# Gathering experts for tile 0 ahead of tile 1, with the top-k choices issued as per-tile jobs

## The chip, the cores and the metric

The kernel runs on one core of one Trainium2 chip. The metric is the device time of one launch in microseconds: 2239.51 us before, the median of three runs (2231.84 to 2247.47). The core has TensorE (PE, its weight loads are PEld), VectorE (DVE), ScalarE (ACT), GpSimd (POOL) and SyncE (SP), each with its own instruction stream in program order. They wait for one another on semaphores. SP issues the loads of weights, POOL the indirect loads (gathers).

## What is computed

The reference is a decoder trunk with two layers over 256 tokens of width 1024. Each layer first mixes tokens (convolution, RWKV-7 and a sparse-attention group side by side, then one output projection), then runs PEER, a product-key expert layer. Cut to what matters here:

```python
def _peer(h, wq, k1, k2, u, v):                       # 2 chunks of 128 tokens
    q = (hc @ wq).reshape(PEER_CHUNK, PEER_HEADS, PEER_QDIM)
    s1 = jnp.einsum('chd,nd->chn', q[..., :half], k1)
    s2 = jnp.einsum('chd,nd->chn', q[..., half:], k2)
    v1, i1 = lax.top_k(s1, 16); v2, i2 = lax.top_k(s2, 16)
    sc, ci = lax.top_k(v1[..., :, None] + v2[..., None, :], 16)   # of 256
    e = i1[ci // 16] * 128 + i2[ci % 16]              # 16 experts per token and head
    gw = jax.nn.softmax(sc)
    hid = einsum('chkd,cd->chk', u[e], hc)            # 16384 x 1024 float32 table u
    return einsum('chk,chkd->cd', gelu(hid) * gw, v[e])           # and v
```

Every token reads 8 heads x 16 experts = 128 rows of 4 KB from `u` and as many from `v`, in each layer.

## The kernel before

Tokens are two tiles (t = 0, 1) of 128, one token a partition. A layer has a front (all of the token mixing, the norms, the first queries) and a gather.

**The gather.** The 128 experts of a token are cut into 16 groups of 8 (`GROUP`), so a layer has 32 groups g: 0 to 15 are tile 0, 16 to 31 tile 1. Head h of tile 0 gives groups 2h and 2h+1. One gather moves one row of `u` (or of `v`) for each of 128 tokens, 512 KB. There are 8 buffers for `u` rows (`u_ring`) and 8 for `v` rows (`v_ring`), one per k in a group. POOL issues, for group g, the pairs u(g,k), v(g-1,k) for k = 0 to 7 (`gather`, L507), after copying the group's indices (`fetch_indices`, L513): the `v` rows of a group come one group after its `u` rows. u(g,k) waits until DVE has used u(g-1,k); v(g,k) until PE has used v(g-1,k).

DVE's `experts(g)` forms the dot products of the 8 `u` rows with the token (L1223), waits for ACT's gelu and multiplies by the softmax weight (L1232). ACT makes a diagonal matrix from each of the 8 factors (L785), and PE's `experts(g)` multiplies it with the `v` row into PSUM (L1716, two matmuls per row, four passes in the trace).

**The choices.** `choose(t, h)` on DVE (L1164 to L1204) reads the key scores of a head from PSUM, finds the two top-16 lists, the top 16 of their 256 sums, and writes the 16 indices; `choice_ready` then releases POOL. The key scores are two small matmuls per tile on PE (`key_scores`, L1697) after the head's query (L1689) and ACT's copy of it. For both tiles together, the orders by hand in the gather are:

- DVE, for h = 0 to 7: choose(0, h+1), experts(2h), choose(1, h), experts(2h+1), normalise.
- PE, for h = 0 to 7: experts(2h), key_scores(h+2), queries(h+3), experts(2h+1).

All 16 choices of a layer thus lie in tile 0's half; tile 1's half is a loop of experts only. Queries and scores are of both tiles at once, over alternating PSUM banks.

**The front.** SP streams weights through a ring of two 2 MB slots, and six chunks of `ada_w` (the modulation) through two early places. DVE sums a modulation chunk over its 8 row blocks (`reduce_chunk`, L844 and L846), PE finishes it (L1298, L1303). The list `SCHEDULE` at the end of the file sets the order of attention units, the triangular inverse (`level`, `join`), the recurrence (`chunk`, `update`) and the group norms, read by each of PE, DVE and ACT. After it come, in code order, the output projection of tile 0 and then tile 1 (L1665, `n` over `B_OUT`), norm 2, the transposes and the queries of head 0.

## Time and profile before

| | us |
|---|---|
| median of three runs | 2239.51 |
| lowest, highest | 2231.84, 2247.47 |
| the profiled execution's own time | 2232.37 |
| its span | 2230.6 |
| PE, DVE, ACT, POOL busy | 1727.7, 1325.4, 445.0, 1171.4 |
| second layer: from 1115.3 to | about 2221 |
| in it: first gather issued, first `u` row used | 1453.10, 1466.86 |

The profiled execution is 7.1 us below the median. The second layer is the one used for the rows below; the first has the same program. Of a timeline, each row has its start in us from the span's start, its length, engine, line, operation and in brackets how long the engine sat idle before it, and what released it.

### The profile page before, as it was taken

Reading aid. Unit: us, or ns where it says so; the run is one execution under the profiler, and the core shown is the slowest. Engines: PE = TensorE matmul, PEld = TensorE weight load, DVE = VectorE, ACT = ScalarE, POOL = GpSimd, SP = SyncE. Lnnn points to the kernel's source line nnn. Section 1 sums busy time; section 2 is a strip of 40 time slices with the busy share of each in tenths; the row PEclk is TensorE's granted clock in tenths of the full one; section 3 lists DMA queues with packets and bytes.
Section 4 is the critical chain, followed back from the end, with each engine's and each line's share of the span. In section 5 each row is a group of like instructions: output and inputs, shape, how many; then the busy total and the mean of one; then the engine's idle time right before and its main releaser. Section 6 shows DMA issues by size and latency. Waiting matters only on the chain. (4 is left out here: it accounts for less than half of the span.)

```text
span 2230.6 us, 20941 instructions
## 1 busy us (share of the span) xinstructions
PE 1727.7 (77%) x5841; PEld 917.8 (41%) x5841; DVE 1325.4 (59%) x3030; ACT 445.0 (20%) x1028; POOL 1171.4 (53%) x1196
## 2 busy tenths in 40 slices
PE   5999986788776677667779999868887666776776
PEld 3887654344322222222248876534433222222222
DVE  4945558788885444444359555577788754444443
ACT  1132231212122111111111332211222211111111
POOL 2000005777777777777520000067777777777774
PEclk9978998999999999999979799989999999999999
DMA  8650237999999999999887402479999999999997
GB/s 307 241 197 1 76 109 265 336 364 355 346 365 345 348 390 371 352 360 367 299 318 252 156 1 79 151 266 358 351 349 361 361 349 355 365 367 364 366 364 272
DMA packets 210027, 646.66 MB, mean 290 GB/s; under 512 B 19012, under 2 KB 30624, under 8 KB 209952
## 3 DMA queue, kind: packets, MB, share of 16 engines
q0 software_dynamic: 147456, 536.94, 65.1%
q1 hardware_dynamic: 62496, 108.78, 13.9%
q8 instruction: 40, 0.66, 0.1%
q14 instruction: 35, 0.29, 0.0%
HBM read 644.59 MB, written 1.05 MB: 289 GB/s over the span
## 5 line engine op out<-in xcount | busy, mean ns | idle before, releaser
L1716 PE MATMUL bank<-scratch,nsa 128*128 128x512 f32 x2048 | 1017.4, 627 | 409.9 <-DMA scratch<-in_peer_v_dram,idx_cur 349.9
L1223 DVE CUSTOM_DVE_ANT_0 scratch<-scratch,tok 128x1024 f32<-128x1024 f32 x512 | 616.4, 1224 | 501.1 <-DMA scratch<-in_peer_u_dram,idx_cur 497.3
L1716 PEld LDWEIGHTS bank<-scratch,nsa 128*128 128x128 f32 x2048 | 364.6, 195 | 1053.5 <-issue 506.6
L507 POOL DMA_INDIRECT scratch<-in_peer_v_dram,idx_cur x512 | 576.5, 1126 | 156.1 <-issue 135.1
L507 POOL DMA_INDIRECT scratch<-in_peer_u_dram,idx_cur x512 | 548.2, 1071 | 208.3 <-issue 116.0
L785 ACT ACTIVATE nsa<-ident,act_w 128x128 f32<-128x128 f32 x512 | 205.4, 401 | 1081.8 <-PE bank L1716 1054.5
L513 POOL COPY idx_cur<-idx_all 128x8 int32 (+1 forms) x64 | 20.3, 317 | 647.1 <-DVEq L1206 646.8
L1323 PE MATMUL bank<-hT,wring 128*128 128x256 f32 x640 | 144.1, 388 | 0.2 <-DMA wring<-in_w_in_dram 0.2
L1323 PEld LDWEIGHTS bank<-hT,wring 128*128 128x128 f32 x640 | 124.7, 195 | 18.9 <-issue 1.0
L1293 PE MATMUL bank<-wring,cT 128*128 128x512 f32 x72 | 40.5, 697 | 30.2 <-DMA wring<-in_ada_w_dram 30.2
L1665 PE MATMUL bank<-wring,mixT 128*128 128x512 f32 x128 | 56.3, 595 | 5.4 <-DVE mixT L1122 3.7
L1461 PE MATMUL bank<-scratch 128*128 128x128 f32 x448 | 57.3, 287 | 0.6 <-DVE scratch L1032 0.6
L1689 PE MATMUL bank<-hT,wring 128*128 128x256 f32 x256 | 56.6, 379 | 0.0
L1461 PEld LDWEIGHTS bank<-scratch 128*128 128x128 f32 x448 | 54.6, 201 | 2.4 <-issue 2.4
L1689 PEld LDWEIGHTS bank<-hT,wring 128*128 128x128 f32 x256 | 48.1, 191 | 6.2
L692 ACT ACTIVATE tok<-bank,stat 128x128 f32<-128x128 f32 (+1 forms) x64 | 26.4, 416 | 111.7 <-DVE stat L1082 111.7
L887 DVE SCALAR_TENSOR_TENSOR conv<-conv,cols_p 128x256 f32<-128x256 f32 x120 | 47.7, 478 | 0.0
L846 DVE SCALAR_TENSOR_TENSOR tok<-scratch,cT,tok 128x512 f32<-128x512 f32 x56 | 42.1, 752 | 2.0
L779 ACT ACTIVATE gel<-hid 128x8 f32<-128x8 f32 x64 | 13.4, 209 | 147.4 <-DVE hid L1223 147.3
L1223 DVE DVE_READ_ACCUMULATOR2_ANT hid<- 128x1 f32 x512 | 42.0, 82 | 0.0
L1570 PE MATMUL bank<-nsa 64*128 64x256 f32 (+1 forms) x128 | 39.9, 393 | 0.0
L1082 DVE TENSOR_REDUCE stat<-bank 128x2 f32<-128x256 f32 (+1 forms) x32 | 17.8, 557 | 36.7 <-PE bank L1572 36.4
(314 smaller groups left out, 1574.6 us busy)
## 6 DMA issues: line engine op xcount, KB each, us to landing
wring<-in_ada_w_dram SPq DMA_DIRECT2D x24, 1024.0 KB, 7.4
scratch<-in_ada_w_dram SPq DMA_DIRECT2D x24, 1024.0 KB, 10.6
wring<-in_w_in_dram SPq DMA_DIRECT2D x20, 1024.0 KB, 7.3
wring<-in_w_out_dram SPq DMA_DIRECT2D x8, 1024.0 KB, 6.2
wring<-in_peer_wq_dram SPq DMA_DIRECT2D x8, 1024.0 KB, 6.3
scratch<-in_peer_u_dram,idx_cur POOLq DMA_INDIRECT x512, 6.2
scratch<-in_peer_v_dram,idx_cur POOLq DMA_INDIRECT x512, 6.2
scratch<-in_peer_wq_dram SPq DMA_DIRECT2D x4, 1024.0 KB, 7.1
```

The costliest lines, as they stand in the source:

```text
L507: pool.indirect_dma_start(ring[:, k, :], None, table, bass.IndirectOffsetOnAxis(ap=at, axis=0)).then_inc(landed[k], 16)
L785: act.activation(diag[k % 2], ident[:, :], ACT.Copy, scale=act_w[:, b * GROUP + k:b * GROUP + k + 1])\
L846: ins = stt(out=total, in0=weights(i, k), scalar=cT[:, k:k + 1], in1=total, op0=ALU.mult, op1=ALU.add)
L887: ins = stt(out=cval[:, i, :], in0=win, scalar=col(row), in1=cval[:, i, :], op0=ALU.mult, op1=ALU.add)
L1223: dve.tensor_tensor_reduce(out=row, in0=row, in1=tok3[:, t, :], scale=1.0, scalar=0.0, op0=ALU.mult, op1=ALU.add, accum_out=hid[:, b * GRO ...
L1293: ins = mm(to[:, :], cT[:, k:k + 1].to_broadcast([P, P]), weights(i, k), start=(k == 0), stop=False)
L1323: ins = mm(bank[n % 4][:, i * SEQ:(i + 1) * SEQ], weights(ch, k)[:, cols], hT3[:, k, :], start=(k == 0), stop=(k == KC - 1))
L1461: ins = mm(bank[b + j][:, (u % 4) * P:(u % 4 + 1) * P], lhs[:, u, :], rhs[:, u, :] if rhs is not None else ident[:, :], start=True, stop=True)
L1570: mm(bank[k % 2][:, b * n:(b + 1) * n], qT[rows, h // 2, t * P:(t + 1) * P], keys[rows, h // 4, 0:n], start=True, stop=False, skip_group_c ...
L1665: ins = mm(bank[n - B_OUT][:, :], mix3[:, k, t * P:(t + 1) * P], weights(CH_OUT + i, k), start=(k == 4), stop=(k == 3))
L1689: ins = mm(bank[2 + h % 2][:, j * SEQ + t0:j * SEQ + t1], weights(CH_PEER + h // 2, k)[:, c0:c0 + P], hT3[:, k, t0:t1], start=(k == 0), st ...
L1716: ins = mm(bank[2 * t + c][:, :], diag[k % 2], v_ring[:, k, c * 512:(c + 1) * 512], start=False, stop=False, skip_group_check=True)
```

## The change

The choices become jobs of one tile and one head, `JOBS[n]`, with a query, a score, a choice and a normalisation each for 128 tokens. One `SCHEDULE` now holds the whole layer, the gather as well, and each engine walks through it. Tile 0's output projection, norm, query and choice stand before the last attention units of tile 1; tile 1's norm stands between the groups 0 and 1. In the gather the jobs are issued as below: six of tile 0 and two of tile 1 in tile 0's half, six of tile 1 in its own.

```diff
-                    choose(0, 0)
-                    normalise(1, slice(0, 1))
-                    for h in range(PEER_HEADS):
-                        if h < PEER_HEADS - 1:
-                            choose(0, h + 1)
-                        experts(2 * h, 0, 0)
-                        choose(1, h)
-                        experts(2 * h + 1, 1, 0)
...
+                    for part, i in SCHEDULE:
...
+                        elif part == "choose":
+                            choose(i)
+                        elif part == "weights":
+                            normalise(i)
+                        elif part == "experts":
+                            experts(i)
```

```diff
-SCHEDULE += [("level", 5), ("turn", 10), ("mod", 0), ("join", 5), *turned(11), ("mod", 1), ("solve", 0),
...
+    SCHEDULE += {1: [("reduce", 4)], 3: [("reduce", 5)]}.get(_i, [])
+SCHEDULE += [("level", 5), ("turn", 10), ("mod", 4), ("join", 5), ("reduce", 6), ("solve", 0), ("attend", 11),
...
+             ("mean", 1), ("out", 0), ("reduce", 7), ("variance", 1), ("scaled", 1), ("mod", 7), ("add", 0),
+             ("norm", 0), ("attend", 13), ("columns", 0), ("turn", 13), ("query", 0), ("attend", 14), ("score", 0),
+             ("back", 0), ("choose", 0), ("turn", 14), ("attend", 15), ("weights", 0), ("turn", 15), ("query", 1),
+             ("attend", 16), ("turn", 16), ("score", 1), ("attend", 17), ("choose", 1), ("out_nsa", 1), ("out", 1),
+             ("weights", 1), ("experts", 0), ("add", 1), ("norm", 1), ("columns", 1), ("experts", 1), ("back", 1)]
+for _h in range(1, 8):
+    _n = []
+    if _h < 7:
+        _n.append(job(0, _h + 1))
+        SCHEDULE += [("query", _n[0]), ("experts", 2 * _h), ("score", _n[0]), ("choose", _n[0])]
+    else:
+        SCHEDULE += [("experts", 2 * _h)]
+    if _h >= 6:
+        _n.append(job(1, _h - 6))
+        SCHEDULE += [("query", _n[-1]), ("experts", 2 * _h + 1), ("score", _n[-1]), ("choose", _n[-1])]
+    else:
+        SCHEDULE += [("experts", 2 * _h + 1)]
+    SCHEDULE += [("weights", _m) for _m in _n]
+SCHEDULE += [("experts", 16), ("finish", 0)]
+for _g in range(17, 32):
+    if _g in (17, 19, 21, 23, 25, 27):
+        _m = job(1, (_g - 13) // 2)
+        SCHEDULE += [("query", _m), ("experts", _g), ("score", _m), ("choose", _m), ("weights", _m)]
+    else:
+        SCHEDULE += [("experts", _g)]
```

Around it: queries always use bank 7 and scores bank 6. All eight later modulation chunks go through one 2 MB buffer `side`, half by half, and are summed by DVE; the four that hold shifts and scales become columns (matmuls with one column, L1367) that are applied after the transposes, and only the two gates stay rows. The convolution's group norm moves from the tail of `SCHEDULE` up beside the projections. POOL's wait for `streamed` before its fifth gather goes, one for `y_psum` comes ahead of the first.

```diff
-EARLY = range(CH_MOD, CH_MOD + 6)
+SIDE_AFTER = {CH_IN: (0,), CH_IN + 2: (1,), CH_IN + 4: (2,), CH_CMP: (3,), CH_OUT + 1: (4, 5, 6, 7, 8)}
...
+                    pool.wait_ge(y_psum, T)
                     for g in range(2):
                         fetch_indices(g, g)
                         for k in range(GROUP):
-                            if g == 0 and k == 4:
-
-                                pool.wait_ge(streamed, B_PEER + 2)
-                                pool.sem_inc(turns["pool"], 1)
                             gather(u_rows, u_ring, u_landed, u_used, g, k, g * GROUP + k)
```

On PE, in the middle of tile 0's half, the order was as follows (L1716 are the products of experts, 16 instructions a group; L1697 key scores; L1689 queries):

```order
L1716 MATMUL bank<-scratch,nsa 128x512 x32
L1697 MATMUL bank<-conv,nsa 128x128 x4
L1689 MATMUL bank<-hT,wring 128x256 x16
L1716 MATMUL bank<-scratch,nsa 128x512 x32
L1697 MATMUL bank<-conv,nsa 128x128 x4
```

The scores of head h+2 stood behind group 2h, then two groups came (32 instructions) before the next scores. In the changed kernel (L1783 experts, L1765 scores, L1754 queries):

```order
L1754 MATMUL bank<-hT,wring 128x128 x16
L1783 MATMUL bank<-scratch,nsa 128x512 x16
L1765 MATMUL bank<-conv,side_total 128x128 x2
L1783 MATMUL bank<-scratch,nsa 128x512 x16
L1754 MATMUL bank<-hT,wring 128x128 x16
```

The scores still stand behind the group with an even number, but they are now those of the head h+1, with the query ahead of the group.

On DVE, the same place in the changed kernel (L1274 a row's dot product, L1282 the factors, L1209 to L1248 a choice):

```order
L1274 ISA scratch,nsa<-scratch,tok 128x1024
L1274 ISA nsa 128x1
L1282 TENSOR_TENSOR nsa<-nsa,wexp 128x8
L1209 MAX conv<-bank 128x8
...
L1248 TENSOR_SCALAR idx_all<-conv,stat 128x16
L1274 ISA scratch,nsa<-scratch,tok 128x1024
```

The choice that reads the scores of PE's group 2h now follows DVE's own group 2h; before, it followed DVE's group 2h+1.

## Rows read from the trace of the kernel before

**Rows 1.** the page: GB/s moved in each of 40 equal slices of the span

```profile
GB/s 307 241 197 1 76 109 265 336 364 355 346 365 345 348 390 371 352 360 367 299 318 252 156 1 79 151 266 358 351 349 361 361 349 355 365 367 364 366 364 272
```

**Rows 2.** busy time by window, both gather halves (us, engines busy, clock, DMA, GB/s)

```profile
core 0: us, PE busy (x) PEld busy (x) DVE busy (x) ACT busy (x) POOL busy (x), PEclk, DMA share, GB/s
1468.90:1861.00 392.10, 295.90 (x727) 130.04 (x727) 294.49 (x808) 80.40 (x176) 301.51 (x279) 0.96 0.95 348
1861.00:2213.00 352.00, 252.54 (x501) 88.84 (x501) 149.16 (x253) 53.33 (x140) 262.80 (x256) 0.97 0.97 363
```

**Rows 3.** the same for the front of layer 2

```profile
1115.00:1158.00 43.00, 26.86 (x82) 14.45 (x83) 21.88 (x31) 7.35 (x13) 12.46 (x48) 0.74 0.91 318
1158.00:1216.00 58.00, 58.00 (x259) 50.38 (x260) 50.01 (x106) 6.16 (x11) 0.00 (x0) 0.96 0.70 251
1216.00:1287.00 71.00, 67.19 (x385) 58.25 (x385) 38.91 (x70) 21.89 (x45) 0.00 (x0) 0.78 0.51 172
1287.00:1357.00 70.00, 67.71 (x479) 55.11 (x478) 39.53 (x88) 24.09 (x75) 0.00 (x0) 0.98 0.00 1
1357.00:1467.00 110.00, 96.17 (x486) 61.69 (x485) 62.88 (x154) 26.27 (x50) 7.93 (x10) 0.97 0.43 154
```

**Rows 4.** timeline of POOL, handover between two groups

```profile
1636.55 1.21 POOL L507 DMA_INDIRECT scratch<-in_peer_v_dram,idx_cur  x1 [0.31 <-issue]
...
1638.93 1.38 POOL L507 DMA_INDIRECT scratch<-in_peer_u_dram,idx_cur  x1 [0.97 <-POOL idx_cur L513]
...
1662.85 0.96 POOL L507 DMA_INDIRECT scratch<-in_peer_u_dram,idx_cur  x1 [0.97 <-PE bank L1716]
```

**Rows 5.** timeline of PE, the same place

```profile
1642.17 1.96 PE L1716 MATMUL bank<-scratch,nsa 128*128 128x512 f32 x4 [0.56 <-DMA scratch<-in_peer_v_dram,idx_cur]
1643.96 1.05 PE L1697 MATMUL bank<-conv,nsa 128*128 128x128 f32 x8
```

**Rows 6.** timeline of DVE, the same place

```profile
1640.80 1.23 DVE L1223 CUSTOM_DVE_ANT_0 scratch<-scratch,tok 128x1024 f32<-128x1024 f32 x1 [1.32 <-DMA scratch<-in_peer_u_dram,idx_cur]
...
1645.13 0.30 DVE L1164 MAX8 work<-bank 128x8 f32<-128x128 f32 x1 [1.78 <-PE bank L1697]
...
1654.88 1.23 DVE L1223 CUSTOM_DVE_ANT_0 scratch<-scratch,tok 128x1024 f32<-128x1024 f32 x1 [0.19 <-DVE idx_all L1204]
```

**Rows 7.** who waited for the key scores (total us, times, longest)

```profile
DVE work L1164 <- PE bank L1697: 26.9, 12, 4.3
```

**Rows 8.** timelines of DVE and POOL, the gather's start

```profile
1466.86 1.23 DVE L1223 CUSTOM_DVE_ANT_0 scratch<-scratch,tok 128x1024 f32<-128x1024 f32 x1 [0.19 <-DVE idx_all L1204]
...
1468.91 1.16 POOL L507 DMA_INDIRECT scratch<-in_peer_u_dram,idx_cur  x1 [5.92 <-DVE hid L1223]
```

**Rows 9.** the gathers' line: time from issue to landing

```profile
DMA to landing us min/median/max: 4.2/6.2/7.9
```

**Rows 10.** timelines of PE and DVE, norm 2 of tile 1

```profile
1440.47 1.09 PE L1281 MATMUL bank<-ident,tok 128*128 128x128 f32 x8 [2.39 <-DVE tok L833]
...
1441.60 0.69 DVE L837 COPY hT<-bank 128x512 f32<-128x512 f32 x1 [1.19 <-PE bank L1281]
```

**Rows 11.** timeline of DVE, a modulation sum, and a level of the inverse

```profile
1247.62 0.48 DVE L844 TENSOR_SCALAR mixT<-scratch,cT 128x512 f32<-128x512 f32 x1
1248.14 5.47 DVE L846 SCALAR_TENSOR_TENSOR mixT<-scratch,cT,mixT 128x512 f32<-128x512 f32 x7
...
1308.86 0.17 DVE L1072 RECIPROCAL stat<-stat 128x2 f32<-128x2 f32 x1 [0.88 <-ACT tok L692]
```

**Rows 12.** timeline of SP, the query weights

```profile
1426.58 8.88 SPq L410 DMA_DIRECT2D wring<-in_peer_wq_dram  x4
```

**Rows 13.** timeline of PE, output projections

```profile
1409.11 17.43 PE L1665 MATMUL bank<-wring,mixT 128*128 128x512 f32 x40 [1.83 <-DVE mixT L1122]
```

**Rows 14.** timeline of PE, its first expert rows

```profile
1477.16 3.60 PE L1716 MATMUL bank<-scratch,nsa 128*128 128x512 f32 x4 [13.70 <-ACT nsa L785]
1481.67 1.95 PE L1716 MATMUL bank<-scratch,nsa 128*128 128x512 f32 x4 [0.91 <-DMA scratch<-in_peer_v_dram,idx_cur]
```

More of the change, by code:

```diff
@@ new lines, in h1_columns @@
+                    def h1_columns(half):
+                        act.wait_ge(affine_ready, half + 1)
+                        act.wait_ge(hT_psum, 2 * T)
+                        for k in (4 * half, 4 * half + 1):
+                            ins = act.activation(hT4[:, :, k, :], by_tile(bank[4 + k // 2], k % 2),
+                                                 ACT.Identity, scale=affine[:, k + 8:k + 9], bias=affine[:, k:k + 1])
+                            if k % 2 == 0:
+                                s.did(ins)
+                        ins.then_inc(hT_ready, 1)
@@ L1159, in _, with add @@
-                    hT_copies(1, 1)
+                    def add(t):
+                        for i in range(2):
+                            cols = slice(i * 512, (i + 1) * 512)
+                            dve.wait_ge(streamed, B_OUT + 2 * t + i + 1)
+                            part = work[:, 1536 * i:1536 * i + 512]
+                            s.then(tt(part, bank[OUT_BANK[t] + i][:, :], gate2[:, 0, cols], ALU.mult))
+                            tt(x3[:, t, cols], x3[:, t, cols], part, ALU.add).then_inc(x_added, 1)
@@ L1289, in modulation, with column_products @@
+                    def column_products(to, w, c, start, stop):
+                        for q in range(4):
+                            ins = mm(to[:, q:q + 1], w[:, q * P:(q + 1) * P], c, start=start, stop=stop,
+                                     skip_group_check=True)
+                        return ins
+                    def modulation(i, to):
                         j = CHUNKS[i][1]
-                        if 0 in ks:
+                        if i < CH_IN:
                             chunk_wait(pe, i)
-                        for k in ks:
-                            ins = mm(to[:, :], cT[:, k:k + 1].to_broadcast([P, P]), weights(i, k),
-                                     start=(k == 0), stop=False)
@@ L1295, in modulation @@
-                        if ks and K_PE - 1 not in ks:
+                            mm(to[:, 0:4], zero_b[:, :], zero_b[:, 0:4], start=True, stop=False, skip_group_check=True)
+                            for k in range(K_PE):
+                                column_products(to, weights(i, k), cT[:, k:k + 1], False, False)
+                        pe.wait_ge(w_reduced, nth_reduced(i))
+                        total = chunk_total(i)
+                        if j not in (4, 5, 10, 11):
+                            column_products(to, total, ones[:, :], i >= CH_IN, True)\
+                                .then_inc(streamed if i < CH_IN else mod_psum, 1)
@@ L1376, in _ @@
                     ins.then_inc(streamed, 1)
+                    pe.wait_ge(copied, B_CMP)
+                    for n in (2, 3):
+                        modulation(CH_MOD + n, bank[MOD_BANK[n]])
                     pe.wait_ge(bonus_in, 2)
@@ new lines, in score @@
+                    def score(n):
+                        pe.wait_ge(q_ready, n + 1)
+                        if n == 0:
+                            pe.wait_ge(gn_inv, T + 1)
+                        else:
+                            pe.wait_ge(picked, n)
+                        for i in range(2):
+                            ins = mm(bank[6][:, i * P:(i + 1) * P], peer_q[n % 2][:, i, :], peer_kT[:, i, :],
+                                     start=True, stop=True)
+                        ins.then_inc(keys_scored, 1)
@@ L1755, in _ @@
-                    sum_done(0)
-                    pe.wait_ge(copied, N_COPIED)
-                    sum_from_zero(1)
-                    with pe.Fori(TG, NG) as g:
-                        experts(g, 1)
-                    sum_done(1)
+                        elif part == "out_nsa":
+                            out_products(i, 0)
+                        elif part == "out":
+                            out_products(i, 1)
+                        elif part == "keys":
+                            key_transposes()
+                        elif part == "norm":
+                            transposes_h(1, i)
+                        elif part == "back":
+                            transposes_back(i)
+                        elif part == "query":
+                            query(i)
+                        elif part == "score":
+                            score(i)
+                        elif part == "experts":
+                            experts(i)
```

936 lines of the change are left out of this document (489 added, 447 removed).

## The prediction

> **What bounds the kernel now.** I first read the slices of the page [rows 1]. The rate of the DMA engines falls to about nothing in two places, the fronts of the two layers, and stands near 350 GB/s for the rest. In the windows of the second layer's gather [rows 2] the DMA share is 0.95 and 0.97, while DVE is busy 294 of 392 us and 149 of 352: the gather is bound by the transfers, in both halves. In the front [rows 3] PE is busy 58.00 of 58 us, 67 of 71 and 68 of 70, then 96 of 110, and the transfers wait for it. So two numbers decide: how long the front lasts, and whether the gather still keeps the transfers busy.
>
> What keeps them busy is seen at a handover [rows 4 to 6]. POOL issues the last `v` gather of group g at 1636.55 and the first `u` gather of the group after next at 1638.93; 23.92 us later comes the next such place (1662.85), which is one group. At that moment DVE is one group ahead of PE: it ends the `u` rows of group g+1 at 1642.03, and PE ends the `v` rows of group g at about 1644.1, because the `v` rows are gathered a group late. The scores follow on PE, and the choice starts at 1645.13, after a wait of 1.78 us. Over the run 12 such waits sum to 26.9 us [rows 7]. The choice lasts to the next row's start at 1654.88, 9.75 us. The `u` buffers forgive that: the first row is needed 2.05 us before POOL's issue [rows 8], thus by 1660.8, which is 18.8 us after DVE's last row, and only 11.5 are spent.
>
> **The gather after the change.** The choice now stands on DVE behind its own group 2h, but the scores it reads still stand on PE behind the products of group 2h. PE ends those a whole group later than DVE. The wait becomes 1.78 + 23.9 = 25.7 us. During it POOL can finish u(2h+1) and v(2h), and then it stops: u(2h+2,0) needs DVE to use a row of group 2h+1, which is queued behind the choice.
>
> The price, worked from one handover [rows 4 to 6, 8] with the last `v` issue at 1636.55 as the fixed point: scores done and choice begun 1645.13, less 0.5 (one tile's scores are half of the 1.05 [rows 5]), choice 9.75, then 2.05 to POOL: 1656.4 instead of 1638.93, or 17.5 us. Up to 2.0 of these come back, since a gather into an empty queue lands after 4.2 us and one in the crowd after 6.2 [rows 9]. So 15.5 to 17.5; I take the middle, **16.5 us a choice**. The transfers were at 0.95 before, so there is nothing with which to catch up.
>
> How many: jobs 0 and 1 are chosen in the front. The other 14 are in the gather, six of tile 0, two of tile 1 in its half and six in tile 1's half, and each stands directly behind its own group. 14 x 16.5 = **+231 us a layer**.
>
> Further terms, each for a layer:
> - Tile 1's norm between groups 0 and 1. PE's transposes stand behind its group 0, and DVE's scaling out of PSUM behind them, ahead of DVE's group 1: the same stall without the choice. The last `v` issue to the end of the products is 7.6 us [rows 4, 5], transposes 1.09, scaling between the 0.69 of one copy and twice that [rows 10], 2.05 to POOL, less the 2.4 that pass anyway: 9 to 10, less up to 2. **+8.5**.
> - Normalisations. Eight of them now stand between a choice and the next group; three instructions of the size of L1072's 0.17 us [rows 11] and their gaps are 0.6. **+5**.
> - Query weights. Before, they were issued from 1426.58 [rows 12], in the idle part of the front. Now three chunks of 2.1 MB wait for tile 1's output projection, which ends as the gather starts; at 363 GB/s [rows 2] 6.3 MB are 17.3 us, a little of it in idle time. **+15**, between 0 and 17.
> - Pace. Tile 0's half ran at 348 GB/s and tile 1's at 363, which is 16 us. Half the choices and half of the query work leave it. **-12**, between -16 and 0.
>
> **The front after the change.** I walked the new order with the durations of the trace [rows 3, 6, 10, 11, 13].
> - Up to the projections, 43 us [rows 3], mostly transfers (share 0.91): the norm no longer waits for shift and scale. -4, between -6 and 0.
> - To the end of the pair products, 129 us: the two sums of the convolution's norm and two modulations come in (+5), four modulations go (-11), and the one `side` buffer makes PE wait for a load and a sum of 6.0 us [rows 11] (+6). Zero, between -6 and +8.
> - The levels of the inverse, 70 us: two sums of 6.0 us stand on DVE inside a chain where DVE waits 0.88 us [rows 11] for ACT at that place. +10, and -2 for cheaper modulations.
> - The last 110 us. PE is busy 96 of them [rows 3], so overlap can win 14 at most before work leaves. The new chain: recurrence with units 11 and 12, 28; output projection of tile 0 with norm and the last modulation sum, 21 (16 passes are 7.0 us, 40 are 17.43 [rows 13]); residual, norm, transposes, scaling 10; query and scores 7; choice 9.75; attention units 15 and 16, 8.5; second choice 9.75. Sum 94, so -16; tile 1's projection, 14 us on PE, falls beside DVE's group 0.
>
> Together **-12**, of which I keep **-7.5**, since each of the added sums may hold a load or ACT besides; between -30 and +20.
>
> **The sum.** A layer: 231 + 8.5 + 5 + 15 - 12 - 7.5 = +240. Twice: +480. On the profiled execution's own 2232.4 us that is 2712. This execution was 7 below the median of the runs shown, and I say **2715**. A check on the size: DVE may spend 18.8 us between its last row and the next and will spend 25.7 + 9.75, which is 16.6 too much.
>
> **The rivals.**
> *The buffers absorb the wait.* Sixteen gathers are issued between DVE's last row and POOL's stop. If the scores were ready within 18.8 - 9.75 = 9 us of DVE's last row, a choice would cost the transfers nothing. Then a layer is -7.5 + 15 + 5 - 12 + 8.5 = +9, or +0.5 if the norm's stall is absorbed too, and the time 2233 to 2250: no slower than before, and 2200 if the front reaches its good bound. For it speaks that 16 choices a layer cost nothing now. Against it: the decisive point is whether PE is a group behind, and it is, at the handover and in each of the 12 waits [rows 5, 7]. 5%.
>
> *POOL makes up part of it.* After a stall POOL can issue a gather each 1.27 us (0.96 and a gap of 0.31 [rows 4]), against 1.48 on average (23.92 us for 16 is 1.50 at the handover; 744 us for the 504 of the two halves [rows 2] are 1.48). Were the transfers to follow, 32 gathers would win back 6.7 us between two choices. A stall would be 9.8, and the time 2232 + 2 x (137 + 9) = 2524. Against: a DMA share of 0.97. 7%.
>
> *PE stays at half clock.* After 13.70 us of idling the first expert row took PE 3.60 us and the next 1.95 [rows 14], the ratio of 1.2 to 2.4 GHz. In the new gather PE idles some 17 us at each choice. If it then kept to 3.60 for the group behind it, 8 rows would take 28.8 us where 8 pairs of gathers bring them in 23.6, and the last would end about 6.2 late: 28 x 6.2 = +174, or 2886; at half clock throughout, 2 x 32 x 5.2 = +333, or 3045. Against it: the second row was already fast [rows 14], at the duty that the rows have. 6%.
> The Trainium skill (TensorE: Matmul & The Clock Gate, section "Loop structure matters more than you think") says of a loop with a "long DMA wait between every matmul" that "PE goes cold". By that rule, taken to the letter, the time would be this rival's; by the trace [rows 14] a single slow row is hidden, as the next rows catch up, and it is 2712.
>
> *The change does less than it says* does not arise: the two orders show each choice behind its group.
>
> **How the numbers follow.** Forecast 82%, rivals 5, 7 and 6. For the forecast's own range, stalls at 14.5 and at 18.5 give 2656 and 2768, and the front at its bounds 2667 and 2767; with the weights and the pace, 2620 to 2800 holds nearly all of it, and so about 8 in 10 of everything. A measurement of this kernel tells about 1% from no change. Only the first rival is not slower: it is split evenly between within 1% and faster by more. Slower 0.95, same 0.03, faster 0.02.
>
> **What would show it.** The first instruction of a choice (L1209) waits for PE's scores (L1765) 28 times, near 25 us each, some 700 us in all. POOL sits idle ahead of its first `u` gather (L508) about 16 us, 28 times, released by DVE. In the slices the DMA share falls to about 0.75 over the gather, evenly over both halves, as each has eight or six stalls. PE's rows keep 1.95 us but for the first. DVE's group 0 starts some 344 us into a layer, not 352. I am wrong if the waits for scores are short; if they are long and the time is not, the transfers had a reserve that the rows hide.

## The result, and the profile after

| | before | after |
|---|---|---|
| median, four runs each (us) | 2235.68 | 2840.36 |
| lowest, highest | 2228.09, 2247.47 | 2831.51, 2846.42 |
| the profiled execution's own time | 2232.37 | 2846.42 |
| its span | 2230.6 | 2844.7 |

The ratio is 1.270, with a 95% interval of 1.263 to 1.276. The forecast was 2715 us in a range of 2620 to 2800: the sign and the 28 stalls came out as forecast, the size did not. On the profiled executions the change is +614 us where the sum said +480.

The page of the changed kernel, DMA share (tenths) and rate in 40 slices of the span, stands beside [rows 1]:

```profile
DMA  7531287777746666676785213877766566766667
GB/s 263 163 138 67 89 305 259 259 265 271 264 149 247 254 246 251 243 259 251 288 294 176 85 60 127 308 268 263 260 250 237 184 253 233 252 253 249 245 254 283
```

The two troughs of the fronts are where they were. What was a plateau of 350 GB/s is now one of 250, over the whole of both gathers. The busy time by window of the second layer's gather (tile 0's half, tile 1's half) answers to [rows 2]; its columns are the same:

```profile
1768.90:2282.80 513.90, 281.49 (x752) 121.36 (x750) 221.13 (x543) 77.76 (x174) 281.25 (x256) 0.83 0.70 256
2282.80:2786.60 503.80, 274.00 (x736) 117.85 (x735) 214.47 (x525) 71.16 (x163) 281.17 (x255) 0.85 0.69 250
```

No engine is busy for more than 56% of it, and the DMA share is 0.70. Everybody waits. One period of it, at the choice behind group 4. First POOL's timeline:

```profile
1860.48 0.93 POOL L508 DMA_INDIRECT scratch<-in_peer_v_dram,nsa  x1 [0.30 <-issue]
1879.48 1.15 POOL L514 COPY nsa<-idx_all 128x8 int32 x1 [18.06 <-DVEq L1251]
1881.60 0.98 POOL L508 DMA_INDIRECT scratch<-in_peer_u_dram,nsa  x1 [0.97 <-POOL nsa L514]
1882.88 1.95 POOL L508 DMA_INDIRECT scratch<-in_peer_v_dram,nsa  x1 [0.30 <-DVE nsa L1274]
1885.14 1.98 POOL L508 DMA_INDIRECT scratch<-in_peer_u_dram,nsa  x1 [0.30 <-issue]
1887.42 1.99 POOL L508 DMA_INDIRECT scratch<-in_peer_v_dram,nsa  x1 [0.30 <-issue]
1889.72 0.94 POOL L508 DMA_INDIRECT scratch<-in_peer_u_dram,nsa  x1 [0.30 <-issue]
```

Then PE's, which does the scores at the end of its group and then idles:

```profile
1868.98 0.61 PE L1765 MATMUL bank<-conv,side_total 128*128 128x128 f32 x4
1889.65 6.63 PE L1783 MATMUL bank<-scratch,nsa 128*128 128x512 f32 x8 [20.07 <-ACT nsa L782]
1896.92 1.96 PE L1783 MATMUL bank<-scratch,nsa 128*128 128x512 f32 x4 [0.64 <-DMA scratch<-in_peer_v_dram,nsa]
```

And DVE's, with the choice from 1869.62 to 1879.2 and then its rows end to end:

```profile
1869.62 0.30 DVE L1209 MAX8 conv<-bank 128x8 f32<-128x128 f32 x1 [16.65 <-PE bank L1765]
...
1879.36 1.23 DVE L1274 CUSTOM_DVE_ANT_0 scratch<-scratch,tok 128x1024 f32<-128x1024 f32 x1 [0.19 <-DVE idx_all L1248]
1880.51 0.08 DVE L1274 DVE_READ_ACCUMULATOR2_ANT nsa<- 128x1 f32 x1
1880.51 1.22 DVE L1274 CUSTOM_DVE_ANT_0 scratch<-scratch,tok 128x1024 f32<-128x1024 f32 x1
```

The chain is the forecast one: last `v` issue, PE's products, scores, choice, DVE's first row, POOL. It lasts 21.1 us from `v` issue to `u` issue, where [rows 4] had 2.38. Who waited, over the whole run (total us, times, longest):

```profile
POOL nsa L514 <- DVEq L1251: 841.7, 14, 312.1
DVE conv L1209 <- PE bank L1765: 543.5, 32, 23.4
POOL scratch L508 <- DVE nsa L1274: 405.6, 23, 22.8
DVE nsa L1282 <- ACT nsa L776: 182.5, 64, 8.2
```

[rows 7] had 26.9 us in the place of the 543.5. One thing in POOL's rows was not forecast: three of the first four gathers behind the stall take 1.95 to 1.99 us each instead of 0.94.

A measure that the rest of this document uses is the time from POOL's first `u` gather of group 1 to that of group 31, read from POOL's timeline in each layer. It leaves out the front.

| kernel | median us | ratio to before | groups 1 to 31, layer 1 / 2 | layer 2: 1 to 16 / 16 to 31 | gathers of 1.9 us or more, of 1024 |
|---|---|---|---|---|---|
| before | 2235.7 | | 705.1 / 705.6 | 359.2 / 346.4 | 68 |
| after | 2840.4 | 1.270 | 1016.0 / 1017.8 | 513.9 / 503.9 | 109 |
| e1 scores ahead | 2414.9 | 1.084 | 803.5 / 802.9 | 396.9 / 406.0 | 109 |
| e3 scores late, in before | 2481.8 | 1.114 | 832.2 / 831.7 | 482.2 / 349.4 | 84 |
| e5 half rows | 2662.2 | 1.195 | 929.6 / 927.2 | 474.3 / 452.9 | 0 |
| e6 e1, norm in steps | 2381.8 | 1.068 | 790.5 / 788.1 | 381.0 / 407.1 | 96 |
| e7 e1, weights later | 2305.9 | 1.035 | 746.4 / 749.2 | 388.6 / 360.7 | 106 |
| e8 all apart | 2277.8 | 1.022 | 743.6 / 735.8 | 370.2 / 365.6 | 139 |
| e9 e8, quarter query weights | 2269.2 | 1.020 | 723.3 / 732.0 | 367.7 / 364.3 | 130 |
| e10 best order | 2275.4 | 1.018 | 734.0 / 741.1 | 375.9 / 365.2 | 105 |
| e11 one-input rows | 2655.7 | 1.189 | 924.0 / 922.5 | 471.7 / 450.8 | 0 |
| e12 the same, in before | 2067.2 | 0.926 | 626.5 / 626.0 | 313.6 / 312.3 | 1 |
| e13 e10, token in PSUM | 2162.9 | 0.971 | 678.0 / 679.1 | 347.0 / 332.1 | 0 |
| e14 e13, query ahead | 2091.2 | 0.937 | 641.6 / 644.1 | 331.1 / 313.1 | 0 |

The ratios are to the runs of the kernel before on the same chip, whose median lay between 2225 and 2240 us.

### The profile page after: what moved, and what is told of

The parts are those of the page before. It is cut to its first block and busy times, and to the rows that moved or that the text cites. A ratio compares the mean times of both kernels' runs of the same rounds, so it can differ in the third digit from the quotient of the medians.

```text
span 2844.7 us, 21589 instructions
## 1 busy us (share of the span) xinstructions
PE 1781.6 (63%) x6365; PEld 993.8 (35%) x6365; DVE 1331.4 (47%) x3144; ACT 478.8 (17%) x1112; POOL 1215.3 (43%) x1196
## 3 DMA queue, kind: packets, MB, share of 16 engines
HBM read 642.51 MB, written 1.05 MB: 226 GB/s over the span
## 5 line engine op out<-in xcount | busy, mean ns | idle before, releaser
L1783 PE MATMUL bank<-scratch,nsa 128*128 128x512 f32 x2048 | 1055.0, 647 | 940.7 <-ACT nsa L782 633.5
L1783 PEld LDWEIGHTS bank<-scratch,nsa 128*128 128x128 f32 x2048 | 376.9, 201 | 1583.1 <-ACT nsa L782 978.4
L508 POOL DMA_INDIRECT scratch<-in_peer_u_dram,nsa x512 | 572.2, 1118 | 583.4 <-DVE nsa L1274 405.0
L1274 DVE CUSTOM_DVE_ANT_0 scratch<-scratch,tok 128x1024 f32<-128x1024 f32 x512 | 609.8, 1224 | 399.3 <-DMA scratch<-in_peer_u_dram,nsa 395.6
L508 POOL DMA_INDIRECT scratch<-in_peer_v_dram,nsa x512 | 587.7, 1148 | 156.2 <-issue 147.0
L514 POOL COPY nsa<-idx_all 128x8 int32 (+1 forms) x64 | 26.4, 412 | 841.9 <-DVEq L1251 841.7
L782 ACT ACTIVATE nsa<-ident,nsa 128x128 f32<-128x128 f32 x512 | 199.3, 400 | 907.9 <-PE bank L1783 885.4
L1209 DVE MAX8 conv<-bank 128x8 f32<-128x128 f32 x64 | 18.5, 290 | 543.5 <-PE bank L1765 543.5
L1413 PE MATMUL bank<-hT,wring 128*128 128x256 f32 x640 | 145.0, 389 | 2.1 <-DMA wring<-in_w_in_dram 2.0
L1282 DVE TENSOR_TENSOR nsa<-nsa,wexp 128x8 f32<-128x8 f32 x64 | 10.7, 167 | 182.5 <-ACT nsa L776 182.5
L897 DVE SCALAR_TENSOR_TENSOR side_total<-side,stat,side_total 128x512 f32<-128x512 f32 x112 | 84.2, 752 | 6.2 <-DMA side<-in_ada_w_dram 0.6
L776 ACT ACTIVATE nsa<-nsa 128x8 f32<-128x8 f32 x64 | 13.1, 205 | 376.0 <-DVE nsa L1274 376.0
L1754 PEld LDWEIGHTS bank<-hT,wring 128*128 128x128 f32 x512 | 59.5, 192 | 6.7 <-issue 6.7
L1754 PE MATMUL bank<-hT,wring 128*128 128x128 f32 x512 | 59.8, 275 | 0.0
```

The source lines that it names most:

```text
L508: pool.indirect_dma_start(ring[:, k, :], None, table, bass.IndirectOffsetOnAxis(ap=at, axis=0)).then_inc(landed[k], 16)
L514: pool.tensor_copy(idx_cur[:, b * GROUP:(b + 1) * GROUP], idx_all[:, bass.ds(g * GROUP, GROUP)]).then_inc(idx_ready, 1)
L782: act.activation(diag[k % 2], ident[:, :], ACT.Copy, scale=act_w[:, b * GROUP + k:b * GROUP + k + 1])\
L897: ins = stt(out=total, in0=weights(i, k), scalar=cT[:, k:k + 1], in1=total, op0=ALU.mult, op1=ALU.add)
L1274: dve.tensor_tensor_reduce(out=row, in0=row, in1=tok3[:, t, :], scale=1.0, scalar=0.0, op0=ALU.mult, op1=ALU.add, accum_out=hid[:, b * GRO ...
L1413: ins = mm(by_tile(bank[n % 4], i), weights(ch, k)[:, cols], hT4[:, :, k, :], start=(k == 0), stop=(k == KC - 1))
```

## The experiments

### Is it PE's lag of a group? From both sides

The theory was that the scores, which stand on PE behind the same group that the choice follows on DVE, come a group late. Taking the lag away in the changed kernel (e1; the other two places in the same way):

```diff
-        SCHEDULE += [("query", _n[0]), ("experts", 2 * _h), ("score", _n[0]), ("choose", _n[0])]
+        SCHEDULE += [("query", _n[0]), ("score", _n[0]), ("experts", 2 * _h), ("choose", _n[0])]
```

> The changed kernel with one thing altered: the scores of each of the 14 choices in the gather stand on PE ahead of the products of the group that the choice follows, no longer behind them. DVE's place of the choice is as it was. Theory (PE is a group behind DVE, so the scores come a group late): DVE ends group g when PE ends group g-1; then come only the query (3.7 us), ACT's copy and the scores (0.6), so the wait is about 5 us, and with the choice of 9.75 it is 15 us, under the 18.8 that the u buffers forgive. All 28 stalls go, each worth 20.2 us in the trace of the changed kernel: 2840 - 566 = 2275 us, between 2255 and 2300; waits of DVE for scores sum to about 150 us instead of 543; POOL has no idle stretch over 15 us but those of the norm and the front. Rival (the choice's place right behind its own group costs, whatever PE does): 28 x 9.75 us stay, and the time is about 2545. Rival (PE's half clock after idling): the rows of 3.7 us stay few either way, and would not explain more than 28 x 2 us.

Measured: 2414.9 us (1.084, 1.077 to 1.091). DVE's wait for scores fell from 543.5 us to 24.3, so the lag is gone; 425 of the 566 us went with it. Neither theory's number came out. POOL's timeline says where the rest is: tile 0's choices cost almost nothing now (from choice to choice 48.5 to 48.9 us, against 47.1 to 47.4 for two groups before), tile 1's eight cost 7 to 9 each. So it was not the choice's own 9.75 us, which both kinds have.

Putting the lag alone into the kernel before (e3):

```diff
                         experts(2 * h, 0)
-                        if h + 2 < PEER_HEADS:
-                            key_scores(h + 2)
                         if h + 3 < PEER_HEADS:
                             queries(h + 3)
                         experts(2 * h + 1, 0)
+                        if h + 2 < PEER_HEADS:
+                            key_scores(h + 2)
```

> The kernel before with one thing altered: PE does the key scores of head h+2 behind the products of group 2h+1, no longer behind those of 2h (after the queries of head h+3). Nothing else of the change is in it. Theory: six choices a layer (heads 2 to 7 of tile 0) find their scores a group late, so there are 12 stalls of about 20 us: 2236 + 240 = 2475 us, between 2440 and 2500; the wait of DVE's L1164 for PE rises from 26.9 us over 12 times to about 300. Rival (the cost of the change lies in something else that it moved, such as the norm, the weights or the per-tile queries): the time stays within 1% of 2236.

Measured: 2481.8 us (1.114, 1.104 to 1.123), against 2475 expected. The wait, in the view of who waited for whom:

```profile
DVE work L1164 <- PE bank L1697: 304.6, 12, 26.1
```

The six stalls stand in tile 0's half, which became 119.0 us longer in the first layer and 123.0 in the second, so 20.2 each (another 8.1 and 3.0 us fall into tile 1's half, where nothing was altered). In the changed kernel 311 us more stand between groups 1 and 31, of which the norm takes 18 (44.9 us between groups 1 and 2, 26.9 before); 293 / 14 is 20.9 each on average. It is not one price, though: from choice to choice POOL needs 18.7 us more than before in tile 0's half and 22.4 in tile 1's. So the lag alone, put into the kernel before, makes stalls of nearly the size that the change makes in the same half. This settles the mechanism, and that the price is near 20 and not 16.5.

### What tile 1's choices still cost in e1

DVE's timeline at one of them:

```profile
1953.56 0.17 DVE L1282 TENSOR_TENSOR nsa<-nsa,wexp 128x8 f32<-128x8 f32 x1 [6.31 <-ACT nsa L776]
1954.12 0.30 DVE L1209 MAX8 conv<-bank 128x8 f32<-128x128 f32 x1 [0.39 <-PE bank L1765]
...
1968.93 0.17 DVE L1262 TENSOR_REDUCE stat<-wexp 128x1 f32<-128x16 f32 x1 [5.26 <-ACT wexp L770]
```

The choice no longer waits, but the normalisation (L1262), which stands right behind it for tile 1 only, waits 5.26 us for ACT's exponential. ACT comes to it only behind the eight diagonals of its own group, and those go at PE's pace. It is the same lag, one engine further. With the normalisation a group later (e7; shown for tile 1's half, the two places before it likewise):

```diff
-        SCHEDULE += [("query", _m), ("score", _m), ("experts", _g), ("choose", _m), ("weights", _m)]
+        SCHEDULE += [("query", _m), ("score", _m), ("experts", _g), ("choose", _m)]
     else:
         SCHEDULE += [("experts", _g)]
+        if _g <= 28:
+            SCHEDULE += [("weights", _m)]
```

> As e1_scores_ahead, and tile 1's eight normalisations stand one group later (behind the group that follows the choice), as tile 0's always did. In the trace of e1_scores_ahead tile 0's choices cost the transfers nothing (48.1 us from choice to choice), and tile 1's about 7.4 each (54.3 us against 46.9 for two groups before); DVE waits there 5.26 us ahead of the normalisation (L1262) for ACT's exponential, which stands behind ACT's eight diagonals of its own group. Theory (that wait is a second case of the same lag: ACT, too, is a group behind DVE): the wait of DVE for L770 goes from 82.5 us to about 0, DVE spends 22.4 - 5.9 = 16.5 us between its rows, under the 18.8 allowed, and the 16 prices go: 2415 - 118 = 2297, between 2285 and 2325. Rival (tile 1's half is slow for another reason, for instance that its queries and choices are too many for PE or DVE): less than 30 us are gained.

Measured: 2305.9 us (1.035, 1.030 to 1.041), 109 less, near the 118 expected. Tile 1's half fell from 406.0 to 360.7 us. The rival falls.

### The norm, the queries and the query weights

In e6 tile 1's norm is cut into steps that follow each other across engines at least a group apart:

```diff
-             ("weights", 1), ("experts", 0), ("add", 1), ("norm", 1), ("columns", 1), ("experts", 1), ("back", 1)]
+             ("weights", 1), ("experts", 0), ("add", 1), ("square", 1), ("experts", 1), ("root", 1)]
+LATE_NORM = {3: [("scale", 1)], 5: [("columns", 1)], 7: [("back", 1)]}
```

> As e1_scores_ahead, and tile 1's norm is cut into steps that stand several groups apart: sum and square behind group 0, mean behind 1, scaling and transposes behind 3, columns behind 5, transposes back behind 7. Theory (the stall of 22 us between groups 0 and 1 is mainly DVE waiting for ACT and PE, which stand behind their own group 0; the query weights, 6.3 MB or 17 us of transfers, overlap with it): POOL's stall of 22 us goes, the weights' 15 us a layer stay, so 5 to 8 us a layer less than e1: 2262 if e1 is 2275. Rival (the weights cost nothing, as they move while POOL waits): 20 us a layer less, 2235.

Measured: 2381.8 us, 33 less than e1, nearer to the second case. The 44.9 us between groups 1 and 2 became 26.7, 18 less; the next choice, which the norm's stall had covered, now shows with 31.6 us for its group (24.7 in e1).

In e8 the queries stand a group ahead of their scores as well, and the normalisations as in e7; e9 loads one row block in four of three chunks of the query weights:

```diff
+    if _g + 1 in PLACES:
+        SCHEDULE += [("query", PLACES[_g + 1])]
     if _g in PLACES:
         SCHEDULE += [("score", PLACES[_g])]
```

> All steps of the gather that follow one another across engines stand at least a group apart: a query ahead of group g-1, its scores ahead of group g, the choice behind g, the normalisation behind g+1; tile 1's norm in steps as in e6_scores_ahead_norm_split. Theory: no stall of POOL over 5 us is left in the gather, DVE's factors no longer wait 6.3 us for ACT in the groups with a choice, and what is left over the kernel before is the query weights at the gather's start (15 us a layer) less the shorter front (6 us a layer): 2382 - 118 - 10 = 2254 us, between 2230 and 2275. Rival (the transfers don't return to their pace, since POOL's gathers are slowed wherever DVE uses rows end to end): 2290 or more.

> As e8_all_apart, but the three chunks of query weights that are loaded as the gather starts are loaded to a quarter (one row block in four; the others are left out), 1.6 MB instead of 6.3 a layer. Theory (they cost what they take of the transfers): 4.7 MB at 363 GB/s are 13 us a layer, 26 us less than e8_all_apart. Rival (they move in time that is idle for the gathers anyway, as eight gathers wait there for DVE's first row): less than 8 us in all.

Measured: e8 2277.8 us (1.022, 1.016 to 1.028), between the two figures and 24 over the theory's. e9 2269.2 (1.020, 1.015 to 1.025), 9 less than e8 and within both intervals: not the 26 of the theory, so the weights cost little when the norm's steps stand apart, and whether 9 or nothing is inconclusive. What e8 pointed to was its last column: 139 slow gathers, more than any. e10 is e8 with the queries back beside their scores:

> As e7_weights_later, with tile 1's norm in steps as in e6_scores_ahead_norm_split (the queries stay next to their scores, as in e7; only e8 moved them). The time from POOL's second group to its last was, a layer, 705 us before, 748 in e7 and 740 in e8; the norm in steps took 14 off between e1 (803) and e6 (789). Theory (e7's gain and the norm's add up, and what e8 lost in tile 1's half, 366 to 372 us against e7's 360, came from its earlier queries): 748 - 16 = 732 a layer, 2306 - 32 = 2274 us, between 2258 and 2285, so still above the kernel before by about 45, since every choice still takes DVE 16 us in one piece and its eight waiting rows then come end to end. Rival (the norm's cost and e7's don't add up, as with the 31 to 33 us that e6 showed at its first choice): 2290 or more.

Measured: 2275.4 us (1.018, 1.012 to 1.024), as expected to a microsecond, which is partly luck: the two layers took 734.0 and 741.1 us where 732 was expected. The change with the lags of the scores, the normalisations and the norm taken out is thus still 1.8% slower than the kernel before. The other half of the question was now what the slow gathers are.

### Why the price is 21: gathers that DVE slows

Half rows in the changed kernel (e5):

```diff
-                            row = u_ring[:, k, :]
-                            dve.tensor_tensor_reduce(out=row, in0=row, in1=tok3[:, t, :], scale=1.0, scalar=0.0,
+                            row = u_ring[:, k, 0:D // 2]
+                            dve.tensor_tensor_reduce(out=row, in0=row, in1=tok3[:, t, 0:D // 2], scale=1.0, scalar=0.0,
```

> The changed kernel, but DVE's dot products read 512 of a row's 1024 elements (the other half is left out), so a row takes DVE some 0.7 us instead of 1.22. In the changed kernel POOL's first five or so gathers behind each choice take 1.98 us each and the others 0.94. Theory (DVE, while it uses eight landed rows end to end, slows POOL's issuing): the burst lasts half as long, two or three gathers are slow instead of five, and a choice costs some 2.5 us less; with the shorter path from the burst to PE it may be up to 5: 2840 - 70 to 140, so 2700 to 2770 us. Rival (POOL is slow because it starts on an empty queue, or because of its own wait): still five slow gathers behind each choice, and no more than 20 us less in all.

Measured: 2662.2 us, 178 less, and not one gather of 1.9 us or more. The stall itself was as long as before (21.1 us from `v` issue to `u` issue), but the 31 gathers between two stalls took 39.9 us instead of 45.0 in tile 0's half and 46.8 in tile 1's. So the theory held in kind and was short in size: the gathers of 1.9 us or more did not become fewer, they vanished (the longest took 1.47). Worked out from the timelines of POOL and DVE with full rows (second layer; what DVE does in the first 0.94 us of a gather, for nine tenths of them or more): beside rows a gather of the changed kernel takes 1.69 us on average (100 of them), and one of the kernel before 1.61 (72). Beside DVE's other work, choices above all, it takes 0.97 (95, kernel before), and beside an idle DVE 0.94. A gather beside rows is thus often slow and not always. A row is 1.145 us from start to start, a slow gather 2.28, twice that.

Rows of the same length with one input (e11), and the same in the kernel before (e12):

```diff
-                            dve.tensor_tensor_reduce(out=row, in0=row, in1=tok3[:, t, :], scale=1.0, scalar=0.0,
-                                                     op0=ALU.mult, op1=ALU.add,
-                                                     accum_out=hid[:, b * GROUP + k:b * GROUP + k + 1])\
+                            dve.tensor_reduce(hid[:, b * GROUP + k:b * GROUP + k + 1], row, AXX, ALU.add)\
```

> The changed kernel, but DVE's dot product of a row is replaced by the plain sum of the row's 1024 elements (the product with the token is left out): one input from SBUF instead of two, and about as long (128x512 took 0.69 us in this operation, so some 1.2). In the changed kernel a gather that POOL issues while DVE uses rows end to end takes 1.69 us on average over 97 of them, others 0.94, and in the run of half rows none took 1.9 or more. Theory P (what slows POOL is DVE's second input from SBUF): no gather takes 1.9 us or more, the 31 gathers between two stalls take 40 us as with half rows instead of 45, and the time is near 2660 to 2690. Theory L (any operation of 1.15 us end to end slows it, since a gather waits twice for its end: 2.28 us is two rows): some 109 slow gathers as before, and 2840 within 1%. The Trainium skill (SBUF - State Buffer, section Who interferes with whom) says that an instruction of DVE with two SBUF inputs contends with one of GpSimd that reads SBUF; by that rule it is theory P.

> The kernel before with the same replacement: DVE's rows are plain sums (the product with the token is left out). It had 68 gathers of 1.9 us or more and a DMA share of 0.97. Theory (where no stall leaves the queue empty, slow issues are hidden, as POOL is ahead): at most 15 us less, 2210 to 2230 us, beside a kernel before of about 2226. Rival (POOL's issues set the pace of the kernel before, too): 31 gathers in 40 us would be 20.6 a group instead of 22.7 to 24, and 2 x 32 x 2 to 3 us less, so 2040 to 2100.

Measured: e11 2655.7 us, no slow gather, theory P. The rows in e11 (out, in, count; busy us, mean ns) are as long as the products were:

```profile
L1274 DVE TENSOR_REDUCE nsa<-scratch 128x1 f32<-128x1024 f32 x512 | 600.5, 1213 | 259.3 <-DMA scratch<-in_peer_u_dram,nsa 256.3 <-DVE wexp L1264 0.2
L508 POOL DMA_INDIRECT scratch<-in_peer_u_dram,nsa x512 | 481.6, 941 | 596.5 <-DVE nsa L1274 470.1 <-issue 121.6 <-PE bank L1781 2.9
```

e12 gave 2067.2 us (0.926, 0.920 to 0.931): the theory, which was mine, fell, and the rival was right. Its gather halves, beside [rows 2]:

```profile
1386.70:1700.00 313.30, 260.47 (x676) 119.99 (x676) 273.65 (x650) 72.21 (x159) 230.34 (x255) 0.98 1.01 398
1700.00:2012.00 312.00, 235.90 (x484) 81.81 (x485) 153.72 (x144) 54.57 (x139) 229.11 (x255) 1.00 1.02 403
```

Nearly every group takes 20.8 us there, which is 16 gathers at 1.24 (0.94 and 0.30) and 0.97 for the indices. That the sums pick other experts than the products would is not the reason: the first layer's choices are made from the same values as before, and it gained as much (626.5 us, 705.1 before). So the kernel before was not bound by its transfers, at a share of 0.97 and 348 to 363 GB/s: they go at 400 when POOL issues faster. Its own trace says so too. From group 16 to 31 of the second layer POOL never stands idle before a gather for longer than the usual 0.30 us, or 0.97 at the copy of the indices; the 346.4 us are 312.2 for 240 gathers at 1.24 and 15 copies at 0.97, and 33.7 by which gathers took longer than 0.94. By the page "SBUF — State Buffer" of the Trainium skill (section "Who interferes with whom") an instruction of DVE with two inputs from SBUF contends with one of GpSimd that reads SBUF; the gathers read their indices there. By that rule, the trace agrees: 68 slow gathers with two inputs, 1 with one. The runs e11 and e12 also drop the write of the row's products, so they alone don't tell the input from the output.

### A version that beats both

If the second input is the cause, the token can come from PSUM. PE's transposes already leave it in two banks, from which ACT copied it to SBUF. In e13 DVE reads the banks, and still writes the products to SBUF:

```diff
-                            dve.tensor_tensor_reduce(out=row, in0=row, in1=tok3[:, t, :], scale=1.0, scalar=0.0,
+                            dve.tensor_tensor_reduce(out=row, in0=row, in1=banks[H2_BANK[t] // 2][:, :], scale=1.0, scalar=0.0,
...
+                                pe.wait_ge(u_used, GROUP * TG + RING)
...
-Y_BANK, OUT_BANK, H2_BANK, SUM_BANK = (7, 6), (4, 0), (4, 2), (4, 0)
+Y_BANK, OUT_BANK, H2_BANK, SUM_BANK = (7, 6), (4, 0), (4, 0), (2, 4)
```

> As e10_best_order, and complete: the whole reference is computed. DVE reads the token for its dot products from the two PSUM banks in which PE's transposes leave it, no longer from the SBUF copy, so a row has one input from SBUF and one from PSUM. The sums of the experts move to banks 2, 3 (tile 0) and 4, 5 (tile 1), tile 1's transposes to banks 0, 1. Theory (DVE's second input from SBUF slowed POOL's gathers in the kernel before too: 22.7 to 24.7 us a group there, 20.8 with one-input rows, at 400 GB/s): POOL issues each 1.24 us, 20.8 us a group, no gather takes 1.9 us or more, and a layer's groups 1 to 31 take 626 to 660 us instead of 734 to 741. A choice takes DVE 16 us out of some 16.6 that are then allowed (16 gathers at 1.24, less what was 18.8 at 1.48), so up to 1.5 us may be lost at each of 28: 2275 - 173 = 2102, to 2145 with those: faster than both kernels by 4 to 6%. Rival (what matters is that a row reads two operands at all, whatever memory they are in, or rows from PSUM take longer than 1.3 us): 2230 us or more.

Measured: 2162.9 us (0.971, 0.968 to 0.974). The lines of the page:

```profile
L1283 DVE CUSTOM_DVE_ANT_0 scratch<-scratch,bank 128x1024 f32<-128x1024 f32 x512 | 605.6, 1219 | 293.8 <-DMA scratch<-in_peer_u_dram,nsa 287.5
L509 POOL DMA_INDIRECT scratch<-in_peer_u_dram,nsa x512 | 484.6, 946 | 265.6 <-DVE nsa L1283 121.8
```

No gather takes 1.9 us or more, and 313 of them beside rows take 0.94 on average; a row still takes 1.22 us and still writes its products to SBUF. So it is the second SBUF input, not the output. It missed the expected range by 18 us: at the faster pace the choices, which cost about 2 us each in e10, cost 2 to 4 (43.7 to 45.5 us for two groups, not 41.7), and a layer's first 16 (36.7 us for its group). DVE's 6.35 us of waiting for ACT, behind the copy of the query, was now worth taking out of the groups with a choice. That is e14, e8's order of queries on e13:

> As e13_token_in_psum, with each query a group ahead of its scores, as in e8_all_apart. In the trace of e13 DVE still waits 6.35 us in each group with a choice before it can form its factors, since ACT's gelu stands behind its copy of the query, which PE does only behind its group g-1; so DVE spends 18 us between its rows where 16 gathers at 1.24 us take 20.8 with the index copy, and POOL loses 3.1 to 4.1 us at most choices and 13.6 to 16 at a layer's first. Theory: the 6.35 us go, DVE spends 12 us, and no choice stalls POOL: 13 x 3 and 12 to 15 us a layer less, groups 1 to 31 in 630 to 640 us instead of 678, so 2163 - 2 x 43 = 2077, between 2065 and 2100. Rival (as between e7 and e8, where earlier queries won nothing in tile 1's half): 2150 or more; there the slowed gathers, 139 instead of 106, took the gain, and here none is slowed.

Measured: 2091.2 us (0.937, 0.933 to 0.941), near the 2077 expected: 6.3% faster than the kernel before. The 6.35 us did not go, as the expectation had it, but moved: over the run DVE's factors wait 198.9 us for ACT, 190.1 in e13, now mostly in the group ahead of the choice (5 to 7 us there). In tile 1's half the time from the start of a group's last row on DVE to the start of the next row was 18 us at a choice and 2.5 in between; now it is 14 and 8, neither of which POOL has to wait for long. Its middle stretch of the second layer's gather, by windows:

```profile
1450.00:1750.00 300.00, 251.61 (x752) 119.32 (x751) 210.71 (x546) 74.15 (x164) 210.37 (x235) 0.97 1.01 397
1750.00:2050.00 300.00, 244.85 (x659) 107.05 (x657) 199.39 (x482) 69.51 (x157) 220.46 (x245) 0.98 1.02 403
```

From group 16 to 31 a layer takes 313 us, POOL's own pace. The queries that won nothing in e8 win 72 us here; what an edit is worth depends on which limit the others have left. The token in PSUM was not tried in the kernel before, whose queries and scores use more banks.

## Why the prediction was right and wrong

- **What bounds the kernel.** Wrong. I took a DMA share of 0.95 to 0.97 [rows 2] for a limit of the transfers. e12 moved the same bytes at 400 GB/s. The limit was POOL's issuing, which DVE's rows slowed: in tile 1's half of the kernel before POOL had no idle time beyond its usual gaps.
- **The wait of a group.** Right. DVE waits 543.5 us over 32 times for scores, 18.9 us on average in each of the 28, not 25.7, because it nearly always spends another 6.3 just before, at its factors (L1282), where ACT stands behind the copy of the query. Together that is about 25.
- **The number of stalls, 14 a layer, evenly over both halves.** Right: 28 idle stretches of POOL, 17.7 to 22.2 us.
- **The price of one, 16.5.** This is the step that failed; it measured 20.9 on average, 18.7 in tile 0's half and 22.4 in tile 1's. Of my chain the part from the last `v` issue to the choice was 9.1 to 9.4 us, not 8.1, the choice 9.7, with the normalisation 10.4 in tile 1's half, and the `u` issue 2.2 later: 18.7 to 19.4 above the usual 2.38, not 17.5. From that I took off 1.0, the middle of 0 to 2.0, as given back behind the stall. In truth nothing came back: DVE uses its eight landed rows end to end, and beside those POOL often needs 2.28 us a gather. In tile 0's half the 31 gathers between two stalls take 45.0 us, as long as before; in tile 1's they take 46.8, where they had taken 43.7, and that is lost on top of the chain. Without it (e5, e11) 5 to 7 us a choice do come back, 28 times. The range had ends of 14.5 and 18.5, since I never asked what DVE's burst does to POOL, though the trace of before has such gathers, where DVE works off the rows that landed during a choice (POOL's timeline of the kernel before, just behind the handover of [rows 4]):

```profile
1655.86 1.06 POOL L507 DMA_INDIRECT scratch<-in_peer_v_dram,idx_cur  x1 [0.30 <-issue]
1657.22 1.99 POOL L507 DMA_INDIRECT scratch<-in_peer_u_dram,idx_cur  x1 [0.30 <-issue]
1659.51 1.98 POOL L507 DMA_INDIRECT scratch<-in_peer_v_dram,idx_cur  x1 [0.30 <-issue]
```

- **The pace, -12.** Wrong in kind: I counted it as won because half the choices leave tile 0's half. After the change two groups with one choice take 66.1 us in tile 0's half (47.4 before) and 68.6 in tile 1's (46.1 before). The stretches without a stall did not get shorter than before in either half, so there is nothing to take off.
- **Norm +8.5, weights +15.** The sum was near (23.5; measured 21 over groups 1 to 3), the parts were not: with the norm in steps 18 went, and with a quarter of the weights about 4 (half of the 9 between e8 and e9, which is within their noise). DVE waits 24.0 us for ACT's square, behind the diagonals of group 0. Whether the weights lengthen that stall, as PE's rows are 4.0 us apart just then, is open.
- **The front, -7.5.** Near: DVE's group 0 begins 7.2 us earlier in the first layer, 4.2 in the second.
- **The sum.** A layer: choices 72 us above my 219 (231 less 12), the norm, weights and normalisations 7 or 8 below, the front 2 above: 66 a layer, which is nearly all of the miss of 134 on the profiled run. Of the 72, the price of a choice makes 60 and the pace 12.
- **The rivals.** *The buffers absorb the wait* fell, with e1 showing the condition under which they do. *POOL makes up part of it* fell in its number (2524 us), but the reason that I gave against it was wrong: the transfers can follow, DVE stands in the way. *PE stays at half clock* fell: two rows of eight are slow behind a stall (6.63 us for both at a granted clock of 0.59, then 1.96 at 1.00), PE waits for transfers again at the third, and the granted clock of the gather is 0.83 to 0.85. The Trainium skill (TensorE: Matmul & The Clock Gate, section "Loop structure matters more than you think") lets PE go cold in such a loop; by that rule, the trace agrees for these two rows only, and they were on no path that set the end.

## What to carry to other kernels

Where engines run a pipeline in a fixed order and one is a group behind, look at whatever crosses from the late engine to the early one, at each hop: scores, exponential, norm. Put a group between the step and its reader where the wait, with the work behind it, outlasts what the buffers forgive; where it stays within that, as the query's in e10, moving it won nothing until the pace rose. A DMA share near 1 says that transfers are in flight, not that they could go no faster; look at the issuing engine's gap between two issues, and at what makes some of them twice as long. Where GpSimd issues the gathers and DVE works beside them, try DVE's second operand in PSUM; here it took 113 us off (e10 to e13).

## What the hardware showed that was not expected

- A gather that POOL issues beside DVE's rows (two SBUF inputs, 1.15 us each, end to end) took 1.6 to 1.7 us on average and up to 1.99, not 0.94; with rows of half the length 1.05, with one input (e11, e12) or with the second input in PSUM (e13, e14) 0.94. In the kernel before 68 of 1024 took 1.9 us or more, and with one-input rows, one of 1024, it ran in 2067 us.
- 512 KB gathers moved at 398 to 403 GB/s at a share of 1.01 to 1.02, while a share of 0.97 had gone with 348 to 363.
- Reading one 128x1024 operand from PSUM instead of SBUF left the row's duration at 1.22 us.
